# Issuing 28 of 96 expert weight conversions in the projections instead of in attention

**Profile.** One profiled execution on the slowest core, in us unless ns is written; L12 is line 12 of the kernel. 1 busy time (PEld: TensorE's weight loads), 2 busy tenths in 40 slices (PEclk: granted clock), 3 DMA queues, 4 the chain that ended last, 5 costly groups with the idle time before them and its releaser, 6 DMA issues. The chain is left out here.

```text
span 3425.9 us, 55424 instructions; the slowest of 8 cores (3297.2 to 3425.9 us)
## 1 busy us (share of the span) xinstructions
PE 2668.1 (78%) x17943; PEld 1681.7 (49%) x17943; DVE 1397.9 (41%) x2926; ACT 1678.5 (49%) x2283; POOL 766.1 (22%) x794
## 2 busy tenths in 40 slices
PE   1599999999857999999989999991877887887000
PEld 1244444444435777778778875661433443443000
DVE  1244544444333424424424428888212222222566
ACT  1334444343246999999989981221322222222222
POOL 1011110111100000000000002342444455543444
PEclk9799999999978999999999999995989999999555
DMA  9957665554488889889899969965789646547887
GB/s 189 242 157 194 181 185 171 161 146 123 94 143 129 121 114 124 128 120 127 133 115 120 130 108 296 305 228 167 245 293 323 217 139 211 178 149 230 259 261 265
DMA packets 299894, 618.50 MB, mean 181 GB/s; under 512 B 114691, under 2 KB 167331, under 8 KB 282148
## 3 DMA queue, kind: packets, MB, share of 16 engines
q0 software_dynamic: 94096, 295.90, 44.4%
q1 hardware_dynamic: 205524, 319.06, 31.1%
HBM read 786.79 MB, written 249.58 MB: 303 GB/s over the span
## 5 line engine op out<-in xcount | busy, mean ns | idle before, releaser
L1067 ACT ACTIVATE pTt<-pSa 128x1024 bf16<-128x1024 f32 x1072 | 988.5, 1327 | 96.9 <-PE pSa L1027 95.7
L1050 PE MATMUL pOa<-pTt,w_gu 128*128 128x256 bf16 x2112 | 328.2, 276 | 64.9 <-DVE pTt L1102 52.4
L1027 PE MATMUL pSa<-w_kvq 96*128 96x256 bf16 x2112 | 328.9, 277 | 21.8 <-DMA w_gu<-V_d 11.0
L1050 PE MATMUL pOa<-pTt,vs1f 128*128 128x256 bf16 x2112 | 327.4, 275 | 15.1 <-DVE ev L1121 6.2
L1027 PE MATMUL pSa<-kq1f 96*128 96x256 bf16 x2112 | 323.0, 273 | 4.6 <-issue 4.5
L1657 PE MATMUL pG_e<-d_wg,d_xT 128*128 128x512 bf16 x768 | 213.6, 428 | 96.3 <-ACT d_xT L1682 52.8
L1050 PEld LDWEIGHTS pOa<-pTt,w_gu 128*128 128x128 bf16 x2112 | 206.0, 98 | 97.0 <-issue 69.1
L566 PE MATMUL pP<-hT,w_ab 128*128 128x512 bf16 x1024 | 239.9, 383 | 10.2 <-DVE gao L840 7.6
L1079 DVE RECIPROCAL rden<-ev 64x64 f32<-64x64 f32 x512 | 239.8, 513 | 15.6 <-DVE ev L1121 11.3
L1102 DVE TENSOR_TENSOR pTt<-pTt,tri_bf 128x128 bf16<-128x128 bf16 x128 | 28.8, 225 | 514.9 <-ACT pTt L1067 514.9
L1050 PEld LDWEIGHTS pOa<-pTt,vs1f 128*128 128x128 bf16 x2112 | 205.7, 98 | 49.6 <-issue 21.1
(11 more groups left out here) (247 smaller groups left out, 3997.9 us busy)
## 6 DMA issues: line engine op xcount, KB each, us to landing
Y_d<-d_ysb SPq DMA_DIRECT2D x96, 512.0 KB
WB_d<-w_gate POOLq DMA_DIRECT2D x32, 1024.0 KB
WB_d<-w_up POOLq DMA_DIRECT2D x32, 1024.0 KB
WB_d<-w_down POOLq DMA_DIRECT2D x32, 1024.0 KB
xk<-x_oth SPq DMA_DIRECT2D x32, 512.0 KB, 6.3
xTt<-xT_oth SPq DMA_DIRECT2D x16, 1024.0 KB, 11.3
xk<-x_own SPq DMA_DIRECT2D x32, 512.0 KB, 8.1
xTt<-xT_own SPq DMA_DIRECT2D x16, 1024.0 KB, 7.7
```

The lines of the kernel that those rows point to most:

```text
L1027: ins = pe.matmul(p[:, a * 256:(a + 1) * 256], lhsT=K[:, sl[3] * 128:(sl[3] + 1) * 128], rhs=Q[:, sl[2] * 256:(sl[2] + 1) * 256], start=Tr ...
L1050: ins = pe.matmul(pO[i % 2][:, 0:256], lhsT=V[:, sl[3], :], rhs=P[:, a * 256:(a + 1) * 256], start=sl[4], stop=sl[5] and i % 2 == 1)
L1067: act.activation(out=pTt[n % 4][:, 0:w], in_=pS[n % 3][:, 0:w], func=AF.Exp, scale=0.125).then_inc(*pT_set.one())
```

**Old kernel.**

- median of 3 runs: 3414.01 us (3400.66 to 3512.72)
- profiled execution: 3427.45 us
- its span, slowest core (core 3): 3425.9 us
- spans of the 8 cores: 3297.2 to 3425.9 us
- PE, ScalarE, VectorE, GpSimd busy: 78%, 49%, 41%, 22%
- GpSimd-issued DMA (software queue): 295.90 MB, 44.4% of 16 engines
- SyncE-issued DMA (hardware queue): 319.06 MB, 31.1% of 16 engines
- a conversion's issue on GpSimd: 491 ns, first at 960.8 us, last at 2019.5 us
- store of a gate tile (GB_d), issue to landing: 2.7 us median

**Computes.**

```python
proj = h @ w_in[l]
p_a, q, k, v, gate_a, gate_b = jnp.split(proj, splits, axis=-1)
y_a = spatial_gating_mixer(p_a, ...) @ w_branch_a[l]
y_b = moba_attention(q, k, v) @ w_branch_b[l]
merged = jax.nn.sigmoid(gate_a) * y_a + jax.nn.sigmoid(gate_b) * y_b
x = x + g1[:, None] * (merged @ w_out[l])
...
def expert_block(args):
    xb, e = args
    hid = jax.nn.silu(xb @ w_gate[e]) * (xb @ w_up[e])
    return hid @ w_down[e]
```

**Patch.** The DMA that converts unit u is unchanged (same source, same destination). Units 0 to 27 are issued in the projections, one ahead of each of the four stores of Q in own groups 1 to 7; units 28 to 95 are issued in attention, every 1072 // 68 = 15 items. The four semaphores move to the bank that lasts over stages.

```diff
-        keep = Bank(nc, gs, "k", 19)
+        keep = Bank(nc, gs, "k", 23)
...
+            def convert(u):
+
+                if u >= 4:
+                    pool.wait_ge(*cv_st[u % 4].at(u // 4))
+                pool.dma_start(out=WB_d[u % 3][(u // 3) * 128:(u // 3 + 1) * 128, :], in_=w_src[u % 3][u // 3]).then_inc(*cv_st[u % 4].ld())
...
                         for r in range(4):
+                            if o >= 1:
+                                convert(4 * (o - 1) + r)
                             pool.dma_start(out=QT_d[r, :, o * 512:(o + 1) * 512], in_=qT[:, r, :]).then_inc(*qt_st.ld())
...
             NCV = 96
-            every = NI // NCV
+            every = NI // (NCV - 28)
...
-                    if n % every == 0 and n // every < NCV:
-                        u = n // every
+                    if n % every == 0 and 28 + n // every < NCV:
+                        u = 28 + n // every
```

More of the change, by code:

```diff
@@ L141, in build @@
         eng, hwq, swq = Bank(nc, gs, "e", 72), Bank(nc, gs, "h", 26), Bank(nc, gs, "s", 14)
-        keep = Bank(nc, gs, "k", 19)
+        keep = Bank(nc, gs, "k", 23)
         kq0, kq1, oneh0, oneh1, ga_st0, ga_st1, gb_st0, gb_st1, mod_st, vone = keep.take(10)
-        g_here, xt_here = keep.take(6), keep.take(3)
+        g_here, xt_here, cv_st = keep.take(6), keep.take(3), keep.take(4)
         kq_here, oneh, ga_st, gb_st = [kq0, kq1], [oneh0, oneh1], [ga_st0, ga_st1], [gb_st0, gb_st1]
+        w_src = [w_gate.rearrange("e (p k) f -> e p (k f)", k=8), w_up.rearrange("e (p k) f -> e p (k f)", k=8),
+                 w_down.rearrange("e (p k) f -> e p (k f)", k=4)]
         SB0 = -(-nc.sbuf_base // 64) * 64
@@ L907, in build @@
             (c_here, wst0, wst1) = hwq.take(3)
[L908 to L911, removed]
+            (wbb_here,) = swq.take(1)
+            wst_here = [wst0, wst1]
             def kpos(kind, i, t):
```

**Outcome.** Slower: a run takes 2.8% more time than it did.

The change made the kernel slower: the time after over the time before is 1.0275, with a 95% interval of 1.0213 to 1.0337. The profiled execution took 3506.26 us against 3427.45 us.

A forecast was written before the change was run, and what follows sets the result against it. Attention was taken as bound by ScalarE's exponentials, with DMA load costing time only where it makes a head late. The sum was 3414 - 18 (attention) + 10 (projections) = 3406 us; the forecast was 3404 us, range 3362 to 3446 us.

The forecast's parts named there:

- The failed step: In the projections, waits for gate stores (ScalarE 22.7 us, VectorE 13.0 us) grow half as much again: some 10 us added.
- The bound: In each own group of the projections, four conversions, at most 9.4 us each, fill the DMA engines up to 38 us.
- The DMA share of 0.60: In the projections before the change, DMA stands at 0.60 and PE at 93.78 of 100 us.
- The opposite side: In the projections, delayed loads and gate stores stall PE some 12 us per group, 84 us; kernel 3480 us; slower chance 0.08.
- Attention's gain: In attention, thinner conversions remove PE's 11.0 us of V load waits and part of other waits: 18 us off.
- Two windows: In attention, two 200 us windows hold 201 and 199 exponentials against 216, 15 and 17 short, or 30 us.
- the square roots: In the projections, GpSimd's square roots stand behind four issues of 0.49 us, which was taken as nothing.
- bound by the exponentials: In attention, ScalarE starts 216 exponentials in an undisturbed 200 us, 0.926 us each, busy 197.59 us.

**Why the prediction was wrong.**

The forecast was 3404 us, within 2% of the time before. The kernel came out 2.75% slower; its profiled execution took 3506.26 us, above the range's upper end of 3446.

**Main cause.** The 28 conversions hold up transfers of the projections that have little slack, and the projections grow by 154.2 us on core 3 (960.3 to 1114.5 us), while attention shrinks by 57.4 us and the rest by 18.0: +78.8 us (on the mean of the cores +159.9, -57.8 and +14.0). In a group read closely, four conversions issued together on GpSimd's queue, behind loads of x, kept the 16 DMA engines nearly full for 42 us, and gate stores issued meanwhile landed in 22.4 us by median instead of 2.7. Over the whole kernel the stores of Q went from 6.0 to 32.8 us and the loads of x for the other groups from 6.3 to 18.8 us. What waited depended on where the conversions were:

- As the change has them, ScalarE waited 173.6 us for the stores of its two gate B buffers, up to 20.4 us at a time.
- With six gate B buffers instead of two, PE waited 150.4 us (on core 7) for a small weight load issued behind the four conversions on their queue, and the kernel took 1.0387 of the time before.
- With the four issued in the other groups, about 90 us ahead of the next gates, ScalarE waited 129.8 us for loads of x and 71.0 us for stores of K, and the kernel took 1.0548 of the time before.
- With the conversions issued singly in the own groups, most of them beside the gates, the projections ended at 1102.6 us instead of 1118.3 (means of the cores). So the bunching isn't the whole cause: where there are two buffers, a single conversion is enough.
- One at a time at other places and with six gate B buffers, the 28 conversions cost the projections 75.7 us on core 3, half as much, and the kernel took 0.9993 of the time before (0.9930 to 1.0056). Places and buffers were changed together there, and why the other half stays is open.

**The failed step** is the price of the 28 conversions in the projections: "Half as much again, partly hidden from PE, is some 10 us added." Measured were 154.2 us. It scaled the old waits for gate stores (22.7 and 13.0 us) by a factor, as if the extra load were spread evenly. A wait isn't proportional to mean load: the third gate tile of a group waits for as much of the queued traffic as is left when it is due, in the seven groups 8.8 to 20.4 us, 111.5 us together, where before the change most of these waits were under 3 us and the longest 5.0.

**The bound was right and its consequence was not drawn.** It was said that four conversions fill the DMA engines for up to 38 us in each own group. In the group read closely GpSimd's queue took 83.6% of 42 us, 35 us of all 16 engines, a weight load included; with SyncE's transfers beside it they stayed full until 47 us after the first conversion was issued. In the trace before the change the third gate tile of that group starts 26.5 us after the first store of Q (291.97 to 318.51 us). The bound less this gap leaves some 11 us in each group, an estimate of 80 us in seven, from rows that were there to be read. The DMA share of 0.60 was read as room; it is a mean, and the same trace has these tenths in 40 slices of 285 to 400 us:

```profile
DMA  9998965950224569732222400504999993999989
```

**The opposite side was described and priced too low.** It had conversions holding back x loads, gate stores and the small GpSimd loads until PE stalls 12 us per group, 84 us, and 3480 us, at a chance of 0.08. All three waits were seen, each as the largest in one of the kernels above. Measured were 154.2 / 7 = 22 us per group.

**A term was missing: PE's clock.** In the group at 300 us PE stood idle for 17.92 us. Its granted clock was 1.00 before that (2.4 GHz) and 0.50 after it, from 344 to 355 us (1.2 GHz), and eight matmuls with w_ab took 3.62 us instead of 1.89. Over 150 to 950 us the granted clock fell from 0.98 to 0.91 on average. The 1024 matmuls with w_ab took 263.9 us after the change and 239.9 before, so 24 us more of PE's time went into the same matmuls.

**Attention's gain had the right sign and a third of its size:** 18 us taken, 57.4 us measured on core 3 (58 us on the mean of the cores). Two windows were counted as short by 30 us, and part of that was taken. But the 216 exponentials in 200 us of the best window (one every 0.926 us, of which each lasts 0.915) make 993 us of all 1072, and attention took 1083.6 us before, some 30 us of it at its start, in which ScalarE waits as long after the change (34.3 and 32.3 us). Some 60 us were there to be gained, and the change took nearly all of it. In a run with all 96 conversions kept in attention, beside the 28 in the projections, attention took 1064.9 us against 1025.6 (means of the cores), so some 39 us of the gain come from the thinner conversions, and where the rest comes from is open. The conversions fell from 78.8% to 40.9% of the DMA engines, by the row of GpSimd's queue between 1310 and 1490 us (packets, MB, share), which before the change reads

```profile
q0 software_dynamic: 844, 18.29, 78.8%
q1 hardware_dynamic: 11583, 3.27, 10.7%
```

and after it

```profile
q0 software_dynamic: 624, 13.63, 40.9%
q1 hardware_dynamic: 12252, 3.35, 13.9%
```

The V loads of the heads landed in 46.9 and 48.9 us by median before (two tiles, 16 loads each), and in 20.6 and 15.5 us after. Before, a head's load was issued over nearly 100 us (1149.29 to 1248.1 us), and a head lasts about 135 us (1083.6 / 8), so little slack was left.

**What held:** GpSimd's eight issues in a group, of 0.51 to 0.58 us each, cost the square roots nothing that shows (VectorE waits 9.9 us for them before and after); attention was bound by the exponentials, and is so more nearly now.

The Trainium skill, page "DMA: Bandwidth & Descriptors", section "Queues, rings and completion order", says that a DMA engine takes turns between its queues and switches only at the end of a packet. The trace agrees in that both queues moved data during the burst (83.6% and 17.3% of the engines), and in that shorter packets brought the longest gate store wait from 20.4 to 13.7 us. By that rule alone shorter packets might have been expected to free the gate stores; they didn't: with each conversion cut into rows of 4 KB the waits summed to 164.0 us, against 173.6.

**What to carry to other kernels.**

Before moving background DMA into a stage with idle DMA time, look at the idle time in slices, not as a mean, and list for each transfer that is in flight there how late it may land: buffers ahead times the time of one tile. Place background transfers one at a time, each shorter than the smallest slack around it, and not in front of a load that someone waits for on the same queue; here spreading them out and deeper buffers together halved the loss and didn't remove it. When a wait is cured with buffers, run it to see which wait stood behind it: here the next one was nearly as long (150.4 us of PE on one core, where 173.6 us of ScalarE had been read on another).

**What the runs showed of the hardware.**

- The same conversion costs more DMA time when it is crowded. From the rows of the two queues above, in attention: 78.8% of 180 us over 18 conversions is 7.9 us of all 16 engines each before, and 40.9% of 180 us, 73.6 us, over the 13 that moved 13.63 MB is 5.7 us after. Per MB written the crowded one takes 1.4 times as long, so thinning them out gave attention more than a share of 28 in 96. Why, this study doesn't show.
- Conversions went as large packets: 844 packets for 18.29 MB in that window, 21.7 KB on average. Cutting their rows to 4 KB pieces made them short, at no gain.
- The projections lost 154.2 us for 28 conversions, 5.5 us each, close to the engine time of one conversion, though DMA was busy only 0.74 of the time. That looks like a law, each conversion costing its own engine time wherever it goes. The kernel with other places and deeper buffers, which lost 75.7 us at a DMA share of 0.78, shows that it isn't one.
